# Attention rows: two reciprocals a step, copied to 128 columns and turned by one transposition, in place of one spread per unit

## The chip, the cores and the metric

One core of a Trainium2 chip. The time is device microseconds (us) of one launch; before the change the median of three runs is 2279.63 us (2277.64 to 2280.48). The engines are TensorE (PE; its weight loads PEld), VectorE (DVE), ScalarE (ACT), GpSimd (POOL) and SyncE (SP), each with its own queue, held together by semaphores.

## What is computed

Four layers on 512 tokens of width 1024 (with 256 context tokens in the first two), all in fp32. Five stretches hold an attention; in each a head's output is

```
s = einsum('bqhd,bkhd->bhqk', q, k) * scale          # plus bias or mask
p = softmax(s, axis=-1)
o = einsum('bhqk,bkhd->bqhd', p, v)                  # then times silu(z) in the first two
```

The kernel divides late: it takes exp(s - max) without division, multiplies by the values, and multiplies the 128x128 result by 1/sum, which must then stand along the columns (queries), one value for the 64 partitions of each of a pair's two heads.

## The kernel before, in words

Three attentions share the class `Pairs` (L2190): the latent one (`Latents`, 8 units, 24 steps), the neighbour one (`Neighbours`, 8 units, 32 steps) and the causal one (plain `Pairs`, 8 units, 32 steps). They are what the change touches. The fourth (`Differences`, L2599) overrides the methods concerned.

A **unit** is a pair of heads (a = 0, 1; 64 output partitions each) with a set of blocks of 128 queries; a **step** is one such block t. Neighbour and causal units have four steps; the latent ones alternate between four steps (768 keys) and two (256 keys). In the causal one the steps of a unit have 4, 3, 2 and 1 blocks of 128 keys. Per step s:

- `scores` (L2311): TensorE, one product per head, into PSUM banks 0 to 3.
- `masked` (L2453, with mask) or `maxima` (L2442): VectorE, scaled scores and their maximum; in the masked ones SM has one place per head, so it waits for the exponentials of step s-1.
- `exps` (L2405): ACT, exp with the sum of each query in one column of ATS.
- `turns` (L2327): TensorE transposes the blocks of p in groups of four, banks 4 and 5 by turns.
- copies of the turned blocks to SBUF: by VectorE (L2463) or ACT (L2414), group by group; two places, so the copy of step s waits for the values of step s-2.
- `values` (L2341): TensorE, two heads on 64 columns each, into bank 6. The first of a unit waits for `at_out` of the unit before, since bank 6 is read until then.

Per unit, once its last step's exponentials are there:

- `invert` (L2472): VectorE, one reciprocal over the unit's sums (8 or 4 columns).
- `spread` (L2351): TensorE, right behind the unit's last values. Per step and head a matmul of the reciprocal column, broadcast to 64 columns, with the identity: bank 7 then holds 1/sum along the queries on 64 partitions.
- `finish`: with a gate (latent, neighbour) VectorE multiplies bank 7 by the gate (L2484), then bank 6 by that (L2490; L2548 in the neighbour attention). Without (causal) ACT copies bank 7 to SBUF (L2432), then VectorE multiplies (L2490).

The order on each queue is written out. With lag L (1 latent, 2 neighbour, causal), turn s of the TensorE loop does scores(s), turns(s-L), values(s-L-1), and the spread where that step ends a unit. VectorE in its turn s does finish (of a unit whose last step is s-L-2), masks of s, its copies of s-L, invert (if s-1 ends a unit), then splits for neighbouring stages: `split_rest` (L2586, the low parts of the next pair's queries and keys in the latent attention), `split_lo` (L1302, L1866). ACT does copies of s-L, exps(s), `split_next`, the copy of the rows, `split_hi` (L1297, L1859).

The causal attention's TensorE order is `joined_pe` (L2376), four turns per unit: scores(4k), turns(4k-3), values(4k-4); scores(4k+1), turns(4k-2) and (4k-1), values(4k-3); scores(4k+2) and (4k+3), turns(4k), values(4k-2) and (4k-1), spread; the fourth is empty.

## Time and profile before

| | us |
|---|---|
| median of three runs | 2279.63 |
| the profiled execution, its own time | 2280.26 |
| its span, first to last instruction | 2278.5 |
| TensorE busy | 2207.5 (97%) |
| VectorE busy | 1216.5 (53%) |
| ACT busy | 1018.1 (45%) |
| POOL busy | 382.6 (17%) |
| mean granted TensorE clock, share of full | 0.995 |

How to read the rows: "start us, us, engine line op out<-in xcount [idle before <-releaser]" in a timeline, where PE's fp32 matmuls have two records each and transpositions one; a matmul's duration has its latency in it, so the distance of starts tells what one costs. In the chain of waits each piece is the time that it alone accounts for, from the last instruction backwards. The idle time in brackets is the engine's before that row, with the instruction that ended it. The latent attention lies at about 410 to 546 us of the span, the neighbour one at 862 to 969, the causal one at 1152 to 1226.

### The profile page before, as it was taken

How to read it: one execution, taken by the hardware profiler on the slowest of the kernel's cores; microseconds unless marked ns; L12 is line 12 of the kernel's file. 1: busy time of each engine (PE TensorE's matmuls, PEld its weight loads, DVE VectorE, ACT ScalarE, POOL GpSimd, SP SyncE). 2: the span in 40 equal slices, each digit the busy share in tenths (PEclk: the TensorE clock that was granted, in tenths of full speed). 3: DMA queues.
4: the chain of work that ended last, by engine and by line, in shares of the span. 5: the costliest groups of instructions: out<-in, count | busy, mean ns of one | idle time of the engine just before them, and what ended most of it. 6: DMA issues, size and time to landing. Idle time of an engine off the chain costs nothing.

```text
span 2278.5 us, 32550 instructions
## 1 busy us (share of the span) xinstructions
PE 2207.5 (97%) x12322; PEld 1758.9 (77%) x12322; DVE 1216.5 (53%) x1873; ACT 1018.1 (45%) x1701; POOL 382.6 (17%) x249
## 2 busy tenths in 40 slices
PE   6999999989999999999999999999999999999998
PEld 3998776577778887777877788888888667888886
DVE  6640565564442206744565476664645755666645
ACT  5431557663355426643265433332432764333323
POOL 1342012001232430030002100024200021000243
PEclk9999999999999999999999999999999999999999
DMA  8122241103322212135401322332354013233321
GB/s 312 56 74 88 97 146 21 45 4 137 112 74 63 86 57 79 38 109 148 120 29 38 93 93 93 97 96 93 94 142 124 20 38 93 93 92 96 98 93 46
DMA packets 59152, 200.88 MB, mean 88 GB/s; under 512 B 8140, under 2 KB 8652, under 8 KB 58765
## 3 DMA queue, kind: packets, MB, share of 16 engines
q1 hardware_dynamic: 59020, 199.08, 27.4%
q8 instruction: 89, 1.46, 0.3%
q14 instruction: 43, 0.34, 0.1%
HBM read 187.19 MB, written 2.10 MB: 83 GB/s over the span
## 4 chain that ended last, share of the span: by engine, by line
PE 88%; ACT 5%; DVE 4%; issue 1%; DMA 1%; POOL 0%; SPq 0%; DVEq 0%; ACTq 0%; POOLq 0%
PE PS L935 7%; PE PS L933 7%; PE PS L934 7%; PE PS L3096 4%; PE PS L3094 4%; PE PS L3095 4%; PE PS L2311 3%; PE PS L2341 3%; PE PS L2327 3%; PE PS L1972 3%; PE PS L1126 2%; PE PS L1128 2%; PE PS L1127 2%; PE PS L1932 2%; PE PS L1268 2%; PE PS L1934 2%
## 5 line engine op out<-in xcount | busy, mean ns | idle before, releaser
L933 PE MATMUL PS<-H_HI,W_SPLIT 128*128 128x512 f32 x672 | 265.5, 395 | 0.0
L935 PE MATMUL PS<-H_HI,W_SPLIT 128*128 128x512 f32 x672 | 264.9, 394 | 0.0
L934 PE MATMUL PS<-H_LO,W_SPLIT 128*128 128x512 f32 x672 | 264.6, 394 | 0.0
L519 POOL TENSOR_TENSOR W_SPLIT<-WT,W_SPLIT 128x1024 fp32r<-128x1024 f32 x43 | 104.6, 2434 | 613.1 <-ACT W_SPLIT L508 495.5
L485 ACT ACTIVATE W_SPLIT<-WT 128x1024 fp32r<-128x1024 f32 x80 | 84.8, 1060 | 267.4 <-PE PS L935 267.4
L3444 DVE TENSOR_TENSOR W_SPLIT<-WT,W_SPLIT 128x1024 fp32r<-128x1024 f32 x80 | 98.0, 1225 | 150.2 <-ACT W_SPLIT L485 150.1
L1334 POOL TENSOR_TENSOR OUT_HALF<-WT,OUT_HALF 128x512 fp32r<-128x512 f32 x48 | 71.2, 1487 | 606.1 <-ACT OUT_HALF L1292 606.1
L3430 DVE TENSOR_TENSOR G_LO<-SB,G_HI 128x512 fp32r<-128x512 f32 x43 | 100.4, 2335 | 109.2 <-ACT G_HI L3243 109.2
L934 PEld LDWEIGHTS PS<-H_LO,W_SPLIT 128*128 128x128 f32 x672 | 126.1, 188 | 30.3 <-issue 0.5
L933 PEld LDWEIGHTS PS<-H_HI,W_SPLIT 128*128 128x128 f32 x672 | 126.2, 188 | 29.9 <-issue 0.5
L935 PEld LDWEIGHTS PS<-H_HI,W_SPLIT 128*128 128x128 f32 x672 | 126.2, 188 | 29.7
L3096 PE MATMUL PS<-G_HI,W_SPLIT 128*128 128x512 f32 x344 | 135.2, 393 | 0.0
L3094 PE MATMUL PS<-G_HI,W_SPLIT 128*128 128x512 f32 x344 | 134.8, 392 | 0.1
L3095 PE MATMUL PS<-G_LO,W_SPLIT 128*128 128x512 f32 x344 | 134.2, 390 | 0.0
L1201 DVE TENSOR_TENSOR W_SPLIT<-WT,W_SPLIT 128x1024 fp32r<-128x1024 f32 x42 | 51.4, 1225 | 115.0 <-ACT W_SPLIT L1163 115.0
L2453 DVE CUSTOM_DVE_ANT_0 SB<-PS,SB 128x512 f32<-128x512 f32 (+3 forms) x160 | 78.3, 524 | 60.1 <-PE PS L2311 56.3
L2180 POOL TENSOR_TENSOR W_HALF<-WT,W_HALF 128x512 fp32r<-128x512 f32 x60 | 82.4, 1375 | 164.6 <-ACT W_HALF L2009 164.6
L1163 ACT ACTIVATE W_SPLIT<-WT 128x1024 fp32r<-128x1024 f32 x42 | 44.5, 1060 | 145.9 <-PE PS L1128 98.7
L3241 ACT ACTIVATE W_SPLIT<-WT 128x1024 fp32r<-128x1024 f32 x39 | 41.4, 1061 | 143.0 <-PE PS L3096 143.0
L2327 PEld LDWEIGHTS PS<-SB 128*128 128x128 f32 x640 | 70.7, 142 | 38.0 <-issue 25.8
L2327 PE MATMUL PS<-SB 128*128 128x128 f32 x640 | 90.0, 280 | 9.4 <-ACT SB L2414 7.9
L2414 ACT ACTIVATE SB<-PS 128x512 f32<-128x512 f32 x88 | 49.2, 577 | 98.9 <-PE PS L2327 90.1
(424 smaller groups left out, 5576.4 us busy)
## 6 DMA issues: line engine op xcount, KB each, us to landing
WT<-weights SPq DMA_DIRECT2D x313, 512.0 KB, 3.6
SB<-SB SPq DMA_DIRECT2D x128, 64.0 KB
SB<-weights SPq DMA_DIRECT2D x13, 512.0 KB, 13.5
XT<-tokens SPq DMA_DIRECT2D x8, 768.0 KB, 6.2
SB<-rpb SPq DMA_DIRECT2D x8, 384.0 KB, 3.6
HT<-rpb SPq DMA_DIRECT2D x8, 384.0 KB, 3.8
out<-HT SPq DMA_DIRECT2D x4, 512.0 KB, 2.7
SB<-late SPq DMA_DIRECT2D x1, 1280.0 KB
```

What stands on the lines that cost most here:

```text
L485: act.activation(W_SPLIT[:, s % 2, 0, :], W[:, slot, :], ACT.Copy).then_inc(sem("w_hi"), 1)
L519: g.tensor_tensor(w[:, 1, :], W[:, (g0 + t) % SLOTS, :], w[:, 0, :].bitcast(F32), ALU.subtract).then_inc(sem("w_lo"), 1)
L933: pe.matmul(PS[:, s, :], hi, H_HI[:, c, :], start=(c == 0), stop=False)
L934: pe.matmul(PS[:, s, :], hi, H_LO[:, c, :], start=False, stop=False)
L935: last = pe.matmul(PS[:, s, :], lo, H_HI[:, c, :], start=False, stop=(c == KC - 1))
L2180: g.tensor_tensor(W_HALF[:, h, 1, :], W[:, (self.g0 + w) % SLOTS, h * 512:h * 512 + 512], W_HALF[:, h, 0, :].bitcast(F32), ALU.subtract).t ...
L2327: last = pe.transpose(PS[:, 4 + k % 2, (b - b0) * 128:(b - b0) * 128 + 128], self.p(s, b // nb)[:, (b % nb) * 128:(b % nb) * 128 + 128], I ...
L3094: pe.matmul(PS[:, n, :], hi, ghi, start=first, stop=False)
L3095: pe.matmul(PS[:, n, :], hi, glo, start=False, stop=False)
L3096: last = pe.matmul(PS[:, n, :], lo, ghi, start=False, stop=(u == FC - 1))
L3430: v.tensor_tensor(lo, G[:, t, :], hi.bitcast(F32), ALU.subtract).then_inc(sem("g_lo"), 1)
L3444: v.tensor_tensor(W_SPLIT[:, s % 2, 1, :], W[:, slot, :], W_SPLIT[:, s % 2, 0, :].bitcast(F32), ALU.subtract)\
```

## The change

Each step gets its own reciprocal of two columns (heads 0 and 1), and VectorE copies the two values to a block of 128 columns (64 each) in one of three places of a spare constant area. TensorE turns that block by one transposition into the step's part of bank 7. The transposition of a step stands ahead of its values (in the causal order ahead of the values of that turn), and the first of a unit waits for `at_out` of the unit before. `at_inverted` counts two per step, `at_spread` one. The last product now waits for `at_valued` by itself, since the spread no longer follows the values.

```diff
-            def spread(self, pe, u):
-
-                pe.wait_ge(sem("at_inverted"), self.b["inverted"] + u + 1)
-                for s in range(self.first[u], self.final[u] + 1):
-                    t = self.steps[s][1]
-                    for a in range(2):
-                        last = pe.matmul(self.place(PS[64 * a:64 * a + 64, 7, :], u, t), self.small(32, s, a).broadcast_to([128, 64]),
-                                         self.turned_block(t, IDENT), start=True, stop=True)
-                last.then_inc(sem("at_spread"), 1)
+            def rows(self, s):
+
+                at = con_at + CON["spare"] + 128 * (s % 3)
+                return SB[:, at:at + 128]
+
+            def spread(self, pe, s):
+
+                u, t, _, _ = self.steps[s]
+                pe.wait_ge(sem("at_inverted"), self.b["inverted"] + 2 * s + 2)
+                if s == self.first[u] and u >= 1:
+                    pe.wait_ge(sem("at_out"), self.b["out"] + u)
+                pe.transpose(self.place(PS[:, 7, :], u, t), self.rows(s), self.turned_block(t, IDENT)).then_inc(sem("at_spread"), 1)
...
                     if 0 <= s - self.lag - 1 < self.S:
+                        self.spread(pe, s - self.lag - 1)
                         if s == self.lag + 1 and self.projected:
                             pe.wait_ge(sem("v_out1"), 6)
                         self.values(pe, s - self.lag - 1)
-                        if s - self.lag - 1 in self.final:
-                            self.spread(pe, self.final.index(s - self.lag - 1))
...
-                    for n in ((s - 4,), (s - 4,), (s - 4, s - 3), ())[at]:
-                        if 0 <= n < self.S:
-                            self.values(pe, n)
-                            if n in self.final:
-                                self.spread(pe, self.final.index(n))
+                    here = [n for n in ((s - 4,), (s - 4,), (s - 4, s - 3), ())[at] if 0 <= n < self.S]
+                    for n in here:
+                        self.spread(pe, n)
+                    for n in here:
+                        self.values(pe, n)
...
-                        act.wait_ge(sem("at_spread"), self.b["spread"] + u + 1)
+                        act.wait_ge(sem("at_spread"), self.b["spread"] + self.final[u] + 1)
...
-            def invert(self, v, u):
-
-                v.wait_ge(sem("at_exped"), self.b["exped"] + 2 * self.final[u] + 2)
-                if u >= 2:
-                    v.wait_ge(sem("at_spread"), self.b["spread"] + u - 1)
-                at, n = 8 * (u % 2), len(self.units[u][1])
-                v.reciprocal(ATS[:, 32 + at:40 + at].rearrange("p (a t) -> p a t", a=2)[:, :, 0:n],
-                             ATS[:, 16 + at:24 + at].rearrange("p (a t) -> p a t", a=2)[:, :, 0:n]).then_inc(sem("at_inverted"), 1)
+            def invert(self, v, s):
+
+                u, t, _, _ = self.steps[s]
+                at = 8 * (u % 2) + t - self.cols(u)[0] // 128
+                sums, turned = (ATS[:, base + at:base + at + 8:4] for base in (16, 32))
+                v.wait_ge(sem("at_exped"), self.b["exped"] + 2 * s + 2)
+                v.reciprocal(turned, sums).then_inc(sem("at_inverted"), 1)
+                if s >= 3:
+                    v.wait_ge(sem("at_spread"), self.b["spread"] + s - 2)
+                v.wait_ge(sem("at_inverted"), self.b["inverted"] + 2 * s + 1)
+                v.tensor_copy(self.rows(s).rearrange("p (a n) -> p a n", a=2),
+                              turned.unsqueeze(2).broadcast_to([128, 2, 64])).then_inc(sem("at_inverted"), 1)
...
-                    v.wait_ge(sem("at_spread"), self.b["spread"] + u + 1)
+                    v.wait_ge(sem("at_spread"), self.b["spread"] + self.final[u] + 1)
...
+                v.wait_ge(sem("at_valued"), self.b["valued"] + self.final[u] + 1)
                 self.last_product(v, self.dest(pair)[:, lo:hi], PS[:, 6, 0:hi - lo], self.RT[:, 0:hi - lo]).then_inc(sem("at_out"), 1)
...
-                    if s - 1 in self.final:
-                        self.invert(v, self.final.index(s - 1))
+                    if 0 <= s - 1 < self.S:
+                        self.invert(v, s - 1)
```

## Rows read from the trace of the kernel before

**Rows 1.** The page's chain that ended last, its shares by engine.
```profile
PE 88%; ACT 5%; DVE 4%; issue 1%; DMA 1%; POOL 0%; SPq 0%; DVEq 0%; ACTq 0%; POOLq 0%
```

**Rows 2.** Busy PE, PEld, DVE, ACT, POOL by stretch: neighbour attention, then causal.
```profile
862.00:910.00 48.00, 46.84 (x554) 36.49 (x557) 34.25 (x86) 31.33 (x78) 2.51 (x2) 1.00 0.23 78
1170.00:1220.00 50.00, 50.00 (x499) 35.75 (x500) 37.32 (x122) 34.60 (x108) 0.00 (x0) 1.00 0.01 2
```

**Rows 3.** The list of line L2351, the spread: durations min/median/max in ns.
```profile
L2351 PE MATMUL PS<-SB x352: 272/273/273, 448.8 to 1226.1; 128*64 128x128 f32 x176
```

**Rows 4.** The chain in time, neighbour attention: start us, us, what.
```profile
889.20 1.06 PE PS L2311 x8
890.26 1.03 PE PS L2327 x8
891.29 1.02 PE PS L2341 x16
892.31 0.87 PE PS L2351 x16
```

**Rows 5.** Timeline of one unit of the causal attention.
```profile
1171.99 0.60 ACT L2414 ACTIVATE SB<-PS 128x512 f32<-128x512 f32 x1 [1.25 <-PE PS L2341]
...
1174.08 0.69 DVE L2490 TENSOR_TENSOR SB<-PS,SB 128x512 f32<-128x512 f32 x1 [1.40 <-ACT SB L2432]
...
1174.83 0.85 PEld L2341 LDWEIGHTS PS<-SB 128*64 128x64 f32 x16 [0.17 <-DVE SB L2490]
...
1176.70 0.87 PE L2327 MATMUL PS<-SB 128*128 128x128 f32 x6
...
1177.46 0.69 DVE L2463 COPY SB<-PS 128x512 f32<-128x512 f32 x1 [0.25 <-PE PS L2327]
...
1178.07 0.19 DVE L2472 RECIPROCAL SB<-SB 128x8 f32<-128x8 f32 x1
...
1178.18 0.51 DVE L2453 CUSTOM_DVE_ANT_0 SB<-PS,SB 128x384 f32<-128x384 f32 x1
...
1178.61 0.55 DVE L2453 CUSTOM_DVE_ANT_0 SB<-PS,SB 128x384 f32<-128x384 f32 x1
...
1179.23 0.29 PEld L2311 LDWEIGHTS PS<-SB 64*128 64x128 f32 x2 [0.18 <-DVE SB L2453]
...
1179.64 1.09 PE L2327 MATMUL PS<-SB 128*128 128x128 f32 x8
...
1180.67 0.88 PE L2341 MATMUL PS<-SB 128*64 128x128 f32 x12
...
1181.37 0.60 ACT L2414 ACTIVATE SB<-PS 128x512 f32<-128x512 f32 x1 [1.25 <-PE PS L2341]
```

**Rows 6.** Timeline of VectorE in the differential attention: two small operations, the second waiting.
```profile
1780.67 0.16 DVE L2700 RECIPROCAL SB<-SB 128x1 f32<-128x1 f32 x1
1780.87 0.22 DVE L2702 SCALAR_TENSOR_TENSOR SB<-SB 128x1 f32<-128x1 f32 x1
```

**Rows 7.** Groups by line and shape, VectorE: busy us, mean ns of one | idle.
```profile
L3481 DVE TENSOR_TENSOR SB<-SB 128x128 f32<-128x128 f32 x1 | 0.3, 284 | 0.0
...
L3486 DVE TENSOR_SCALAR SB<-SB 128x1 f32<-128x1 f32 x1 | 0.2, 154 | 0.0
```

**Rows 8.** Timeline of the latent attention where the second pair ends.
```profile
475.82 0.69 DVE L2463 COPY SB<-PS 128x512 f32<-128x512 f32 x1 [2.92 <-PE PS L2327]
...
480.63 0.94 DVE L2586 TENSOR_TENSOR KH_LO<-SB,QK_HI 96x768 fp32r<-96x768 f32 x1
...
481.72 0.36 PE L2594 MATMUL PS<-QK_HI 96*128 96x256 f32 x1 [0.87 <-DVE KH_LO L2586]
```

**Rows 9.** The chain in time at the end of the latent attention's last four-step unit.
```profile
542.41 0.95 issue
...
544.09 0.70 DVE SB L2490
...
544.83 1.09 PE PS L2341 x16
```

More of the change, by code:

```diff
@@ L2224, in __init__ @@
                 for name, n in [("scored", 2 * self.S), ("masked", 2 * self.S), ("exped", 2 * self.S), ("turned", k), ("by_act", a),
-                                ("by_dve", d), ("valued", self.S), ("inverted", self.U), ("spread", self.U),
+                                ("by_dve", d), ("valued", self.S), ("inverted", 2 * self.S), ("spread", self.S),
                                 ("rows", 0 if gate else self.U), ("gated", self.U if gate else 0),
@@ L2400, in exps @@
                 if s == self.first[u] and u >= 2:
-                    act.wait_ge(sem("at_inverted"), self.b["inverted"] + u - 1)
+                    act.wait_ge(sem("at_inverted"), self.b["inverted"] + 2 * self.final[u - 2] + 2)
                 for a in range(2):
```

## The prediction, made before the change was run

> **What bounds the kernel now.** I read the chain of waits first: it runs over TensorE for 88% of the span and over ACT and VectorE for 5% and 4% [rows 1]. So a change that takes work from TensorE and gives work to VectorE is weighed stage by stage: does TensorE have the last word there, or a loop that goes round through VectorE? The table by stretches has VectorE busy 34.3 of 48 us in the neighbour attention and 37.3 of 50 us in the causal one [rows 2]; idle time alone does not say that more work fits.
>
> The list of line L2351 has the old spread: 352 matmul records, two for each of 176 matmuls, from 448.8 to 1226.1 us [rows 3]. Nothing outside the three attentions is touched, and the differential attention has code of its own.
>
> In the neighbour attention the chain is TensorE without a gap: scores 1.06, turns 1.03, values 1.02 us a step, and 0.87 us for a unit's spread [rows 4]. Eight transpositions take as long as 16 records of values: one transposition is 0.109 us (0.87/8), and the two spread matmuls of a step (four records, in pairs side by side) are 0.218. A block's remaining 0.15 us is a boundary; the spread, which follows values of the same shape, shows none.
>
> In the causal attention the chain also names TensorE, but the timeline of one unit shows a closed loop [rows 5]. Times are starts: ACT's copy at 1171.99 waited for the values of step 4k+2; behind it ACT has two exponentials and the copy of the rows, and VectorE's last product starts at 1174.08; the next unit's values wait for it (1174.83, "0.17 <-DVE SB L2490"); scores, turns (1176.70); VectorE's copy waits for these (1177.46); reciprocal (1178.07); two masked maxima (the second 1178.61); the second score of step 4k+7 waits for it (1179.23, "0.18 <-DVE SB L2453"); turns 1179.64; values 1180.67; ACT's copy 1181.37. That is 9.38 us round. The old spread stands outside it: it follows the values that ACT waits for and ends before TensorE comes to the wait for the product. Both ways arrive at 1174.83 together, so whatever lengthens the loop lengthens the unit, and taking the spread out does not shorten it.
>
> **The change, part by part.**
>
> *TensorE.* 176 matmuls go: 88 x 0.218 = 19.2 us. 88 transpositions come: 88 x 0.109 = 9.6 us. They stand ahead of the values, behind the turns, which have their shape, so I add no boundary; a wait inside a turns block adds none either: the eight from 1179.64 to 1180.67 are two groups with waits of their own and lose 0.16 once [rows 5]. If each paid a boundary, that would be 0.15 more a step.
>
> *VectorE.* 24 reciprocals go; 88 reciprocals of 2 columns and 88 copies of 128 columns come, 152 instructions more, the copy waiting for its reciprocal. A reciprocal of one column takes 0.16, and an operation that waits for it starts 0.20 us after it [rows 6]. No copy from SBUF to SBUF is in the trace. From above I take 0.28, an SBUF product of 128x128; from below 0.15, an operation on one column [rows 7]. The next instruction starts some 0.07 before such an end (rows 5: 1177.46 + 0.69, next at 1178.07), so a block of reciprocal and copy holds VectorE 0.20 + 0.21 = 0.41 us (bounds 0.28 to 0.41 with its waits done; I take the upper, since the copy is nearest to the 128-column row). The old one held it 0.11 (1178.07 to 1178.18).
> The Trainium skill, "VectorE: DVE Perf Modes", section "Mode 2×_2P", says that an fp32 copy within SBUF moves two elements a cycle. By that the copy is an estimated 64 cycles at 0.96 GHz, 0.07 us, shorter, and the causal term below 7 x 0.07 = 0.5 us less; no run here shows it.
> The Trainium skill, "Perfetto Trace Analysis", section "Optimizing Scalar/DVE Operations", speaks against the change: some 60 ns of overhead for each VectorE instruction on SBUF, so group. By that the 152 cost an estimated 9 us of VectorE; the rows put a whole small operation at 0.16.
>
> *Neighbour attention* (8 units, 32 steps). TensorE bound: 8 x 0.87 - 32 x 0.109 = -3.5 us. Cover for VectorE: a unit is 3 x 3.11 + 3.98 = 13.3 us; it idles 29% of it, 3.8 us [rows 2], and gets 4 x 0.41 - 0.11 = 1.5. Its copies serve values a step later. Without that cover up to 1.5 us a unit would show. The wait for at_spread ahead of the gate product goes, since the spread is now older than the last values; late next is the product, which waits for at_valued.
>
> *Causal attention* (8 units). On the loop: the transposition for step 4k, with the boundary behind it, between the product and the values, +0.20; the larger VectorE block between 1177.46 and 1178.61, 0.41 - 0.11 = +0.30; the two transpositions for 4k+2 and 4k+3 ahead of the values that ACT waits for, +0.22. Together +0.72 us a unit, hence 10.1. The block of step 4k+2 ahead of the unit's first masks is hidden in the 0.25 us that the copy at 1177.46 idled and in TensorE's own 0.20. Of eight units the first has no product to wait for: 0.11 + 0.30 + 0.22 = +0.6; six rounds of 0.72 are +4.3; at the end the last spread goes and the last block stays, -0.87 + 0.2 = -0.7. Sum +4.2 us. Behind the score that waits (1179.23) are that step's turns, both transpositions, values; behind the values that wait are all scores of the next unit.
>
> *Latent attention* (8 units, pairs of 4 and 2 steps). TensorE and ACT alternate on the chain. Units of 2 steps: 0.44 of spread goes, one transposition of two shows (the other lies in a wait for ACT): -0.33 each, -1.3 for four. First unit of 4: -0.87 + 4 x 0.11 = -0.4. Second and third: the next pair's first score (481.72) waits not for TensorE but for VectorE's split [rows 8]. On the way from its copy at 475.82 it gets two blocks, +0.30 and +0.41, so the unit is +0.7 and +0.1 for a transposition, the third the same less 0.1: +1.5. Fourth: from the end of its values, 542.41, the old chain goes spread, gate product, product, next values at 544.83, 2.42 us [rows 9]; now the gate product is earlier, and 0.3 of latency, 0.70 of product and 0.25 to the values remain: -1.2, with three transpositions -0.8. Sum -1.0 us.
>
> Sum: -3.5 + 4.2 - 1.0 = -0.3. Against the profiled execution (span 2278.5, its own time 2280.26, so 1.8 around it) that is 2280.0. The median of the runs, 2279.63, lies 0.6 lower, so I forecast 2279.3 us. Of SP, POOL and DMA nothing is moved.
>
> **The rivals.**
>
> *TensorE has the last word everywhere* (faster). The loop of the causal attention could loosen, if ACT or VectorE slide ahead when TensorE runs earlier: then 9.6 us net go there as elsewhere, plus 1.2 at the end of the latent attention and less 1.4 for its splits, -9.4: 2270.2. For it: the chain names TensorE all through. Against it: the two waits of 0.17 and 0.18 for VectorE within each unit, in unit after unit.
>
> *Every transposition pays a boundary* (slower). Its own wait, for at_inverted, empties the queue between turns and values: 0.15 us at 32 places in the neighbour attention, 20 in the latent one (four of its 24 lie in waits for ACT) and two on the loop in seven causal units, 66 in all, +9.9: 2289.2. It decides from about 0.07 us each. For it: between blocks TensorE always loses 0.15. Against: the old spread had the same kind of wait and none of it.
> The Trainium skill, "TensorEngine Tiling (Array Packing)", section "Key Properties", says that a change of tiling mode drains the engine; by that the boundary belongs to the change from 128 to 64 columns, which the new order keeps at one. The trace agrees: 0.15 from turns to values, nothing from values to spread.
>
> *The transposition is no cheaper than the pair* (the change does not do what it says): two passes, 0.218 each, give back 9.6 us of TensorE, some 7 of it on the path: 2286. Against: eight turns in 1.03 us.
>
> **How the numbers follow.** Forecast 0.70, TensorE everywhere 0.15, boundary 0.10, two passes 0.05. The forecast's own range is 2275 to 2283.5: the causal term is +2.5 (copy 0.15, splits of the loop absorbed) to +5.5, the neighbour's -3.8 to -2.5, the latent's -3.5 (VectorE's blocks hidden) to +1. A measurement of this kernel can tell about 0.2%, 4.6 us, from no change. Of the 0.70, 0.04 is faster and 0.05 slower. So faster 0.19, same 0.61, slower 0.20. The range takes in the upper half of the first rival (2270.2 gives up a few us where single splits still hold) and the third: 2271.5 to 2286.5; outside are 0.08 below and 0.11 above.
>
> **What would show it.** Right: the neighbour unit falls from 13.3 to 12.9 us with TensorE gapless; the causal unit grows from 9.38 to about 10.1 with TensorE idle for some 1 us ahead of the new transposition, waiting for the last product; 88 transposition records 0.109 apart; a wait for the split at 481.72 that is longer by 0.7 or so. Wrong: a causal unit at 9.0 (first rival), or gaps behind the turns in each step of the neighbour attention (second), or 176 records of the new transposition (third).

## The result, and the profile after

The changed kernel takes 2286.22 us (median of 12 runs, 2279.65 to 2292.91) against 2279.67 us for the kernel before on the same chip (12 runs, 2277.22 to 2283.29): ratio 1.0028, 95% interval 1.002 to 1.0036. Run again later (r11), the same kernel gave 2282.70 against 2278.76 us, ratio 1.0019, interval 1.001 to 1.0028. So it is slower, by some 4 to 6.5 us. The 2286.2 lies outside the forecast's own range (2275 to 2283.5) and just inside the whole one (to 2286.5), which was drawn so wide for two rivals; the 2282.7 of the repeat lies inside both. The forecast was no change.

The profiled execution took 2285.79 us, span 2284.0, 5.5 us more than before. Where they arise is read from the first starts of the lines that begin and end a stage (turns and L1885 for the latent attention, L1972 and L1268 for the neighbour one, turns and L933 for the causal one):

| stage | before, us | after, us | difference | predicted |
|---|---|---|---|---|
| latent attention | 123.94 | 126.00 | +2.06 | -1.0 |
| neighbour attention | 175.01 | 172.66 | -2.35 | -3.5 |
| causal attention | 129.48 | 135.28 | +5.80 | +4.2 |
| the three stretches between and behind | 1427.69 | 1427.74 | +0.05 | 0 |

The prediction had bounds for each: -3.5 to +1 for the latent attention, -3.8 to -2.5 for the neighbour one, +2.5 to +5.5 for the causal one. In this profile all three lie outside.

On the page, the chain's shares have hardly moved; only "issue" goes from 1% to 2% [rows 1]:

```profile
PE 88%; ACT 5%; DVE 4%; issue 2%; DMA 1%; POOL 0%; SPq 0%; DVEq 0%; ACTq 0%; POOLq 0%
```

The table by stretches of the changed kernel shows more (columns as in [rows 2], then the granted clock as a share of full speed, the busy share of the DMA engines, and GB/s; the last row is the middle of the latent attention): in the causal attention TensorE, busy without a gap before, now stands still for 4.5 of 50 us.

```profile
862.00:910.00 48.00, 45.93 (x495) 35.55 (x494) 38.50 (x109) 30.92 (x75) 2.51 (x2) 1.00 0.24 79
1170.00:1220.00 50.00, 45.53 (x388) 30.11 (x384) 39.47 (x147) 32.15 (x98) 0.00 (x0) 1.00 0.01 1
480.00:530.00 50.00, 42.27 (x312) 34.15 (x312) 31.18 (x59) 25.43 (x56) 0.00 (x0) 0.90 0.09 32
```

The list of the new transposition's line (durations min/median/max) has 88 records, one pass each, where the spread had 352 [rows 3]; below it, what TensorE waited for ahead of it, in us and times: seven times VectorE's product L2497, once a causal unit but the first.

```profile
L2356 PE MATMUL PS<-SB x88: 272/273/421, 433.7 to 1230.6; 128*128 128x128 f32 x88
...
  DVE SB L2497: 6.6, 7
```

**Neighbour attention.** The chain in time of the changed kernel, first the start of the stage, then one unit:

```profile
868.52 1.30 DVE SB L2455 x4
869.82 0.61 DVE SB L2465
...
882.40 1.06 PE PS L2311 x8
883.46 1.02 PE PS L2327 x8
884.49 0.11 PE PS L2356
884.60 1.02 PE PS L2341 x16
...
895.25 1.06 PE PS L2311 x8
```

A unit is 895.25 - 882.40 = 12.85 us; TensorE has no gap, the transposition takes 0.11 and the values behind it 1.02 as before [rows 4]. That is the step as predicted. But at the start the turns of the second step come 4.23 us behind those of the first (866.34 and 870.57), where it was 3.32 (864.31 and 867.63). The chain runs over VectorE there, as it did before, and VectorE's masks come late. The timeline at this place, VectorE's first reciprocal and copy and GpSimd's two subtractions (x2, 2.51 us together):

```profile
866.00 2.51 POOL L1334 TENSOR_TENSOR OUT_HALF<-WT,OUT_HALF 128x512 fp32r<-128x512 f32 x2 [8.96 <-ACT OUT_HALF L1292]
867.04 0.16 DVE L2474 RECIPROCAL SB<-SB 128x2 f32<-128x2 f32 x1
867.24 1.36 DVE L2478 COPY SB<-SB 128x128 f32<-128x128 f32 x1
```

This one copy lasts 1.36 us; the other 87 last 0.23. It ends at 868.60, GpSimd at 868.51.

**Causal attention.** Timeline of one unit, to be held against [rows 5]:

```profile
1173.18 0.60 ACT L2416 ACTIVATE SB<-PS 128x512 f32<-128x512 f32 x1 [1.47 <-PE PS L2341]
...
1175.27 0.69 DVE L2497 TENSOR_TENSOR SB<-PS,SB 128x512 f32<-128x512 f32 x1 [0.99 <-ACT SB L2434]
...
1176.11 0.30 PE L2356 MATMUL PS<-SB 128*128 128x128 f32 x1 [0.90 <-DVE SB L2497]
1176.34 1.09 PE L2341 MATMUL PS<-SB 128*64 128x128 f32 x16
...
1178.21 0.88 PE L2327 MATMUL PS<-SB 128*128 128x128 f32 x6
...
1179.58 0.16 DVE L2474 RECIPROCAL SB<-SB 128x2 f32<-128x2 f32 x1
1179.84 0.23 DVE L2478 COPY SB<-SB 128x128 f32<-128x128 f32 x1
1179.98 0.56 DVE L2455 CUSTOM_DVE_ANT_0 SB<-PS,SB 128x384 f32<-128x384 f32 x1
...
1181.08 0.29 PEld L2311 LDWEIGHTS PS<-SB 64*128 64x128 f32 x2 [0.18 <-DVE SB L2455]
...
1182.42 0.38 PE L2356 MATMUL PS<-SB 128*128 128x128 f32 x2
...
1183.44 0.60 ACT L2416 ACTIVATE SB<-PS 128x512 f32<-128x512 f32 x1 [1.47 <-PE PS L2341]
```

ACT's copy comes round after 1183.44 - 1173.18 = 10.26 us, 0.88 more than before. TensorE stands still for 0.90 us ahead of the transposition. The growth sits in three places. From the product to the values it is 1176.34 - 1175.27 = 1.07 us, where it was 0.75: +0.32. From the turns to the second score that waits for VectorE it is 1181.08 - 1178.21 = 2.87 us, where it was 2.53 (1176.70 to 1179.23 in [rows 5]): +0.34. Behind the next turns the two transpositions stand ahead of the values: +0.22. Together that is the 0.88. VectorE's block holds it from 1179.58 to 1179.98, 0.40 us, as taken; but its make-up differs: the copy waits longer for its reciprocal (0.26 from start to start, 0.20 taken) and is itself shorter (0.23, 0.28 taken).

**Latent attention.** Timeline at the second pair, the place of [rows 8]; TensorE's wait is 2.26 us, not 0.87. From VectorE's copy at 475.53 to the split it is 5.55 us, before 4.81: +0.74, the two blocks.

```profile
475.53 0.69 DVE L2465 COPY SB<-PS 128x512 f32<-128x512 f32 x1 [2.82 <-PE PS L2327]
...
481.08 0.95 DVE L2593 TENSOR_TENSOR KH_LO<-SB,QK_HI 96x768 fp32r<-96x768 f32 x1
...
482.18 0.35 PE L2601 MATMUL PS<-QK_HI 96*128 96x256 f32 x1 [2.26 <-DVE KH_LO L2593]
```

And the granted clock: 0.90 from 480 to 530 us (row above). The same stretch of the kernel before:

```profile
480.00:530.00 50.00, 43.61 (x383) 35.57 (x380) 29.81 (x45) 27.94 (x61) 0.00 (x0) 0.97 0.09 33
```

So in the changed kernel TensorE was at the lower of its two levels, 1.2 GHz for 2.4, for some 10 us of this stretch (0.10 x 50 / 0.5), in the kernel before for some 3. It fell at 515.3 us, behind the waits of 0.94 and 1.40 us that ended at 506.9 and 513.4; in the kernel before it fell at 488.0, behind one of 1.04 that ended at 486.1. These waits alone do not decide it: the same kernel's profile in r11 has the same waits (2.26 us ended at 480.6, 1.40 at 511.8) and no fall. TensorE's row there, in the changed kernel and then in r11:

```profile
513.41 0.36 PE L2601 MATMUL PS<-QK_HI 96*128 96x256 f32 x1 [1.40 <-DVE KH_LO L2593]
```

```profile
511.81 0.36 PE L2601 MATMUL PS<-QK_HI 96*128 96x256 f32 x1 [1.40 <-DVE KH_LO L2593]
```

### The profile page after: what moved, and what is told of

Same layout as the page of the kernel before. It is cut to its first block, busy times and chain, and to the rows that moved or that the text cites. A ratio compares the mean times of both kernels' runs of the same rounds, so it can differ in the third digit from the quotient of the medians.

```text
span 2284.0 us, 32284 instructions
## 1 busy us (share of the span) xinstructions
PE 2204.7 (97%) x12058; PEld 1751.4 (77%) x12058; DVE 1240.6 (54%) x2025; ACT 1019.3 (45%) x1701; POOL 382.4 (17%) x249
## 4 chain that ended last, share of the span: by engine, by line
PE 88%; ACT 5%; DVE 4%; issue 2%; DMA 1%; POOL 0%; SPq 0%; DVEq 0%; ACTq 0%; POOLq 0%
PE PS L935 7%; PE PS L933 7%; PE PS L934 7%; PE PS L3101 4%; PE PS L3102 4%; PE PS L3103 4%; PE PS L2311 3%; PE PS L1972 3%; PE PS L2327 3%; PE PS L2341 3%; PE PS L1126 2%; PE PS L1128 2%; PE PS L1127 2%; PE PS L1932 2%; PE PS L1268 2%; PE PS L1934 2%
## 5 line engine op out<-in xcount | busy, mean ns | idle before, releaser
L933 PE MATMUL PS<-H_HI,W_SPLIT 128*128 128x512 f32 x672 | 265.5, 395 | 0.0
L933 PEld LDWEIGHTS PS<-H_HI,W_SPLIT 128*128 128x128 f32 x672 | 126.2, 188 | 30.0 <-issue 0.5
```

The costliest lines, as they stand in the source:

```text
L933: pe.matmul(PS[:, s, :], hi, H_HI[:, c, :], start=(c == 0), stop=False)
```

## The experiments

The table gives, for the profile of each kernel, its stages against the kernel before, the causal unit, and over all its runs the mean granted clock with its extremes. The kernel before had 0.993 to 0.997 and a mean of 0.995 in 106 runs beside these. The ratio is that of the times to the kernel before on the same chip. A single profile can hold a stretch of some 3 us at the lower clock where others have none; it is worth about 1.5 us (in r2 in the neighbour attention, in r4, r7 and r12 at the end of the causal one, in r14 a second one in the latent).

| kernel | latent | neighbour | causal | unit, us | mean clock (range) | ratio (interval) |
|---|---|---|---|---|---|---|
| changed | +2.06 | -2.35 | +5.80 | 10.26 | 0.9931 (0.990 to 0.997) | 1.0028 (1.002 to 1.0036) |
| r1 before | +0.05 | +0.03 | 0.00 | 9.38 | 0.9953 (0.994 to 0.996) | 0.9996 (0.9987 to 1.0005) |
| r2 neighbour only | +0.05 | -0.76 | -0.01 | 9.38 | 0.9948 (0.994 to 0.996) | 0.9987 (0.9978 to 0.9996) |
| r3 latent only | +0.56 | 0.00 | +0.01 | 9.38 | 0.9943 (0.991 to 0.996) | 1.0007 (0.9998 to 1.0016) |
| r4 causal only | +0.03 | +0.01 | +7.32 | 10.26 | 0.9944 (0.993 to 0.995) | 1.0027 (1.0015 to 1.0038) |
| r5 three waits | -0.33 | -3.29 | +3.55 | 9.94 | one run | one run |
| r6 free, late | -0.10 | -3.26 | +1.94 | 9.72 | one run | one run |
| r7 one operation | +2.85 | -1.64 | +10.20 | 10.65 | 0.9950 (all 0.995) | 1.0056 (1.0039 to 1.0073) |
| r8 all | +19.46 | +1.55 | +9.85 | 10.72 | 0.9908 (0.989 to 0.994) | 1.0119 (1.0102 to 1.0136) |
| r9 placed | -0.25 | -3.27 | +1.06 | 9.58 | 0.9956 (0.995 to 0.996) | 0.9990 (0.9981 to 0.9999) |
| r10 neighbour, GpSimd later | +0.08 | -3.26 | +0.01 | 9.38 | 0.9949 (0.994 to 0.996) | 0.9981 (0.9972 to 0.9990) |
| r11 changed again | -0.97 | -3.26 | +5.75 | 10.26 | 0.9948 (0.992 to 0.997) | 1.0019 (1.0010 to 1.0028) |
| r12 block moved | -0.92 | -3.25 | +4.33 | 9.85 | 0.9941 (0.992 to 0.996) | 1.0011 (1.0002 to 1.0020) |
| r13 split first | -0.21 | -3.26 | +5.77 | 10.26 | 0.9952 (0.994 to 0.996) | 1.0014 (1.0005 to 1.0023) |
| r14 before, held | +3.17 | +0.02 | -0.02 | 9.38 | 0.9942 (0.993 to 0.996) | 1.0017 (1.0008 to 1.0026) |
| r15 three kept | -1.78 | -3.27 | -0.45 | 9.31 | 0.9959 (0.995 to 0.997) | 0.9979 (0.9969 to 0.9988) |

**Where the time comes from: one stage at a time.** r1 is the kernel before. r2, r3 and r4 keep the change in one attention and have the old spread and reciprocal in the others:

```
+                kind = {"Latents": "L", "Neighbours": "N", "Pairs": "C"}.get(type(self).__name__, "D")
+                self.by_step = kind not in "LC"      # "NC", "LN"
...
+                        if self.by_step:
                             self.spread(pe, s - self.lag - 1)
```

> The kernel before, unchanged, for the granted clock of each of its runs. In the twelve runs of the changed kernel the time goes with the mean granted clock: 2277.7 us of span at 0.997, 2280.6 at 0.995, 2284 at 0.993, 2286 to 2287 at 0.991, 2290.6 at 0.990. Theory A (a part of the loss is clock that the changed latent attention loses): the runs of the kernel before lie at 0.995 to 0.997, and at an equal clock the changed kernel is only some 2 us slower. Theory B (the clock wanders by itself): the runs of the kernel before spread over 0.990 to 0.997 as well, with the same mean, and the whole 6 us is work.

> The change in the neighbour attention alone. Theory A (three shares that add up: neighbour -2.4, latent +2.0, causal +5.8 in the profiled execution): the span falls by 2.4 us (3.5 of steady gain, less some 1.1 for the first copy of 1.36 us and the end), about 2277 us, ratio 0.999; the first copy takes 1.36 us again, since what holds it up is in this stage. Theory B (the shares hang together, the gain of one stage is given back by a transfer or the clock later): the span stays within 0.5 us of before.

> The change in the latent attention alone. Theory A: the waits of the second and third pair for VectorE's split lengthen (2.3 us ahead of the score that was at 481.7, 1.4 us at the third pair), TensorE's granted clock falls to the lower level for longer in this attention (10 us, not 4) in most runs: mean clock 0.993 or less, time +2 to +3 us, a spread of some 10 us between runs as in the whole change. Theory B (the clock wanders by itself): mean clock as in the kernel before, and the time is +0.5 us or less.

> The change in the causal attention alone. Theory A: a unit takes 10.26 us (9.38 before), the span is +5.8 us, ratio 1.0025, and no clock is lost: the spread between the runs is that of the kernel before. Theory B (the late state of the earlier stages shifts DMA or the clock into this one): a unit at another length, or less than +4 us.

The three differences add up: -0.13%, +0.07% and +0.27% make +0.21%, between the two measurements of the whole (+0.28% and +0.19%). So the shares do not hang together. The causal attention carries the loss. In r4's profile its unit is 10.26 us again; the stage is 7.3 us longer, not 5.8, because the clock fell there once (0.89 from 1220 to 1235 us). In r2 it fell at the start of the neighbour attention (0.91 from 860 to 880 us), which hides 1.6 of the 2.4 us in that one profile; the long copy of 1.36 us was there too. The kernel before keeps 0.994 to 0.996 in r1; the changed kernel's 0.990 to 0.997 and the latent one's 0.991 to 0.996 are wider.

**Three waits, one in each stage.** r5:

```
                     for h in range(2):
+                        if t == 0 and self.att is att_od:
+                            g.wait_ge(sem("at_inverted"), self.att.b["inverted"] + 2)
...
                 if s == self.first[u] and u >= 1:
-                    pe.wait_ge(sem("at_out"), self.b["out"] + u)
+                    if self.gate is None:
+                        pe.wait_ge(sem("at_rows"), self.b["rows"] + u)
+                    else:
+                        pe.wait_ge(sem("at_out"), self.b["out"] + u)
...
+                    self.split_rest(v, s)
                     if 0 <= s - 1 < self.S:
                         self.invert(v, s - 1)
-                    self.split_rest(v, s)
```

> The changed kernel with one edit in each attention, read by stage. Neighbour: GpSimd's two subtractions at 866 to 868.5 start only behind VectorE's first copy. Theory A (the first copy lasts 1.36 us, not 0.23, because GpSimd's instruction, which ends at 868.51, keeps VectorE's copy out of SBUF): the copy takes 0.23 and the stage is 1.1 us shorter, -3.4 against before. Theory B (the first copy is long by itself, or by the weights that a DMA brings in): 1.36 again. Causal: the transposition of a unit's first step waits for ACT's copy of the rows, not for the product. Theory A (it stands on the loop between product and values): the unit falls by 0.23 us from 10.26 to 10.03. Theory B (TensorE comes late to it for another reason): 10.26. Latent: VectorE's split ahead of the reciprocal and the copy. Theory A (the blocks delay the split): the gap ahead of the score of the second pair falls from 2.26 to about 1.5 us, that of the third from 1.40 to 0.6. Theory B (the split is late because ACT's half of it is): no change.

Neighbour: the first copy now takes 0.23 us and the stage -3.29. GpSimd, moved behind it, meets the second copy instead, which takes 0.51. Timeline of GpSimd and of VectorE's two copies in r5:

```profile
864.90 2.50 POOL L1336 TENSOR_TENSOR OUT_HALF<-WT,OUT_HALF 128x512 fp32r<-128x512 f32 x2 [10.49 <-DVE SB L2483]
864.60 0.23 DVE L2483 COPY SB<-SB 128x128 f32<-128x128 f32 x1
866.98 0.51 DVE L2483 COPY SB<-SB 128x128 f32<-128x128 f32 x1
```

The second copy starts at 866.98 and ends at 867.49; GpSimd ends at 867.40. So theory A holds: the wait moves with GpSimd's instruction, from the first copy to the second, and not with the place or the first time. Causal: 9.94 us, 0.32 less, which is the whole growth from product to values (1.07 - 0.75), not only the transposition's 0.23. Latent: the waits fall from 2.26 to 1.85 and from 1.40 to 0.99, by one block of 0.41 each, half of what the theory asked; the block of the step before is still ahead of the split.

**TensorE's part of the causal loop.** r6 has the second edit of r5, and

```
-                    for n in here:
-                        self.spread(pe, n)
+                    if at < 2:
+                        for n in here:
+                            self.spread(pe, n)
                     for n in here:
                         self.values(pe, n)
+                    if at == 2:
+                        for n in here:
+                            self.spread(pe, n)
```

> The changed kernel; in the causal attention the transposition of a unit's first step waits for ACT's copy of the rows and the two of the steps 4k+2 and 4k+3 stand behind these steps' values. Theory A (each piece of TensorE on the loop costs its length): 10.26 - 0.23 - 0.22 = 9.81 us a unit, the rest above 9.38 being VectorE's block and the later start of a TensorE that stood still. Theory B (TensorE's part is hidden, VectorE's block is all of the loss): 10.2 or more.

The products L2504 of two units in its timeline, and the first copy of its neighbour attention with GpSimd's two subtractions:

```profile
1180.07 0.69 DVE L2504 TENSOR_TENSOR SB<-PS,SB 128x512 f32<-128x512 f32 x1 [0.99 <-ACT SB L2441]
1189.79 0.69 DVE L2504 TENSOR_TENSOR SB<-PS,SB 128x512 f32<-128x512 f32 x1 [0.99 <-ACT SB L2441]
862.73 2.60 POOL L1334 TENSOR_TENSOR OUT_HALF<-WT,OUT_HALF 128x512 fp32r<-128x512 f32 x2 [8.95 <-ACT OUT_HALF L1292]
863.96 0.23 DVE L2485 COPY SB<-SB 128x128 f32<-128x128 f32 x1
```

9.72 us a unit: the two late transpositions give 0.22, as predicted. The last two rows were not expected. Nothing of the neighbour attention was edited in r6, yet its copy took 0.23, and GpSimd's pair 2.60 in place of 2.51: this time GpSimd waited. In both traces the copy and GpSimd's second instruction have starts within 3 ns of each other. It is a race that goes either way (r11, r12 and r13: copy 0.23 and GpSimd late; the changed kernel's first profile and r2: copy 1.36), and it is worth 0.9 us of the stage. The recorded starts, at most 4 ns apart in all six, do not tell who will wait.

**VectorE's part.** r7 tried to halve the block with one instruction:

```
-                v.reciprocal(turned, sums).then_inc(sem("at_inverted"), 1)
...
-                v.tensor_copy(self.rows(s).rearrange("p (a n) -> p a n", a=2),
-                              turned.unsqueeze(2).broadcast_to([128, 2, 64])).then_inc(sem("at_inverted"), 1)
+                v.reciprocal(self.rows(s).rearrange("p (a n) -> p a n", a=2),
+                             sums.unsqueeze(2).broadcast_to([128, 2, 64])).then_inc(sem("at_inverted"), 1)
```

> The changed kernel with one instruction of VectorE for each step: the reciprocal reads the two sums as 2 x 64 columns and writes the block of 128, no copy. Theory A (VectorE's block of 0.40 us lies on the causal loop whole, and on the way to the latent attention's splits): with a block of some 0.2 us the causal unit falls by 0.2 to about 10.05, the gap ahead of the second pair's score by 0.4, and the first one of the neighbour attention, which reads SBUF and writes SBUF once, stays short (0.25 us). In all some -3 us against the changed kernel. Theory B (a reciprocal costs in proportion to its columns and is slower than a copy: 0.4 us or more for 128): nothing is gained.

```profile
L2476 DVE RECIPROCAL SB<-SB x88: 935/942/952, 424.5 to 1234.9; 128x128 f32<-128x128 f32 x88
```

The list of its line: a reciprocal of 128 columns takes 0.942 us, one of 2 takes 0.157, so (942 - 157) / 126 = 6.2 ns a column. Theory B was right. It serves as a dose: VectorE is held some 0.4 us longer in each step and the causal unit is 0.39 longer, the wait for the split 0.80 longer (3.06 us), two blocks. r8 (all edits together, on this one operation, and reciprocals a step later) carries the same long instruction into new places and says nothing of the edits:

> All together, and reciprocals of a step one step later, ahead of the copies of the turns instead of behind them. Theory A (nothing of the change is left on a loop): causal unit 9.25 to 9.4 us (9.38 before; the old reciprocal of 0.11 stood on the loop too), neighbour stage -3.4 us, latent stage about -2 us against before: 2273 to 2275 us, ratio 0.997 to 0.998. Theory B (the causal loop has a second part nearly as long, so the unit stays at 9.8 or more): 2278 us or more.

Theory A's numbers did not come. Theory B's bounds are met, but with a block twice as long, so r8 does not decide between them: 10.72 us a unit and +19 us in the latent attention. A large part of the 19 is clock: it is 0.88 from 440 to 570 us, so TensorE is at its lower level for some 31 us of this stage and not for 3, which is worth up to 14 us. r12 moves the block of the changed kernel alone, in the causal attention, and r9 has this, both edits of r6, the split first, and GpSimd behind the third copy:

```
+                    if not self.gate and 0 <= s - 2 < self.S:
+                        self.invert(v, s - 2)
                     if 0 <= s - self.lag < self.S:
                         self.copies_dve(v, s - self.lag)
-                    if 0 <= s - 1 < self.S:
+                    if self.gate and 0 <= s - 1 < self.S:
                         self.invert(v, s - 1)
```

> The changed kernel with copies kept (227 ns), and each piece taken off the loop it lay on. Causal: transposition of a unit's first step behind ACT's copy of the rows, those of 4k+2 and 4k+3 behind values, VectorE's block a step later, ahead of the copy of the turns, where VectorE waits for TensorE for 0.25 us. Latent: split ahead of the block. Neighbour: GpSimd's two subtractions behind the third step's copy. Theory A (of the 0.88 us a unit 0.32 and 0.22 were the transpositions and the rest is VectorE's block): the causal unit falls from 9.72 without the last edit to 9.35 to 9.5. Theory B (the rest is the later start of a TensorE that stood still): 9.7. By A the span is 2278.5 - 3.3 (neighbour) + 0.5 (causal) - 0.3 (latent), about 2275.5, ratio 0.9985; and if the long waits of the latent attention for VectorE are what costs it clock, the mean clock is 0.995 again, else 0.993.

> The changed kernel; only in the causal attention VectorE's reciprocal and copy of a step stand one step later, ahead of the copy of the turns. TensorE's part is as changed. Theory A (VectorE's block costs 0.30 us of each unit's loop by itself): 10.26 falls to 9.9 to 10.0, and the stage by 1.9 us. Theory B (once TensorE's part is on the loop the block matters no more than the 0.14 us that it gave beside the two other edits): 10.1.

The products of two units, in r9 (L2506) and then in r12 (L2497):

```profile
1179.81 0.69 DVE L2506 TENSOR_TENSOR SB<-PS,SB 128x512 f32<-128x512 f32 x1 [1.25 <-ACT SB L2443]
1189.39 0.69 DVE L2506 TENSOR_TENSOR SB<-PS,SB 128x512 f32<-128x512 f32 x1 [1.25 <-ACT SB L2443]
```

```profile
1178.86 0.69 DVE L2497 TENSOR_TENSOR SB<-PS,SB 128x512 f32<-128x512 f32 x1 [1.40 <-ACT SB L2434]
1188.71 0.69 DVE L2497 TENSOR_TENSOR SB<-PS,SB 128x512 f32<-128x512 f32 x1 [1.40 <-ACT SB L2434]
```

By itself the block is worth 10.26 - 9.85 = 0.41 us a unit, its whole length, 0.11 more than theory A's 0.30, which is what the old reciprocal took. Beside the other two edits it gives only 9.72 - 9.58 = 0.14, between the two theories. The 0.20 that r9 has above the old unit is still VectorE's block, as its timeline shows:

```profile
1182.43 0.88 PE L2329 MATMUL PS<-SB 128*128 128x128 f32 x6
...
1183.47 0.68 DVE L2474 COPY SB<-PS 128x512 f32<-128x512 f32 x1
...
1185.16 0.29 PEld L2313 LDWEIGHTS PS<-SB 64*128 64x128 f32 x2 [0.18 <-DVE SB L2464]
```

From the turns to the second score that waits for VectorE it is 2.73 us, 0.20 more than the old 2.53; the other parts of the loop are as they were. VectorE's copy starts 1.04 us behind the turns, where it was 0.76 (1177.46 - 1176.70): the block does not fit into the time in which VectorE waits there, and what sticks out is larger than the old reciprocal that went. So the later start of TensorE (theory B) is not what is left.

**The clock.** r11 repeats the changed kernel; r13 has only the third edit of r5; r14 is the kernel before with a dead instruction ahead of the split:

```
+                if j == 3:
+                    at = con_at + CON["spare"]
+                    v.reciprocal(SB[:, at:at + 192], ONES[:, 0:1].broadcast_to([128, 192]))
                 v.wait_ge(sem("split_hi"), self.hi_at(i, j))
```

> The changed kernel, unchanged, for its granted clock and its first copy. Its first twelve runs had a mean clock of 0.9931 (0.990 to 0.997), the kernel before 0.9949 in 29 runs. Theory A (the changed latent attention loses clock): 0.993 again and a median near 2286 us. Theory B (the low clock of those twelve belonged to that chip or hour; the kernel with even longer waits in the latent attention had 0.995 in four of four): 0.994 to 0.995, and a median of 2282 to 2285 us, the sum of the three stages at an equal clock (+0.2, -2.4 or -3.3, +5.8).

> The changed kernel; only VectorE's split stands ahead of the reciprocal and the copy, which matters in the latent attention alone (gaps ahead of the second and third pair's scores 1.85 and 0.99 us instead of 2.26 and 1.40). Theory A (the waits for VectorE in the latent attention make the granted clock fall for longer in some runs; kernels with waits of 2.26 and 1.40 had mean clocks from 0.990 to 0.997 within one batch, the one with 1.85 and 0.99 only 0.995 and 0.996): all runs at 0.995 or 0.996, median 2.8 us above before. Theory B (the clock has nothing to do with these waits): runs down to 0.992 again.

> The kernel before with one dead reciprocal of 192 columns (by the 943 ns of 128 about 1.4 us) on VectorE ahead of the last split of each of the three later pairs in the latent attention, and nothing of the change. The gap ahead of the second pair's score grows from 0.87 to about 2.2 us, that of the third from nothing to 1.4, as in the changed kernel. Theory A (the waits make the clock fall): single runs at 0.990 to 0.993 and others at 0.997, a wide spread. Theory B: 0.994 to 0.996 as in the kernel before, and some +2 us from the waits themselves.

r11's profile has the latent stage at -0.97 with the same work as the +2.06: the table by stretches has the clock at 1.00 there.

```profile
480.00:530.00 50.00, 42.12 (x353) 34.48 (x354) 31.18 (x58) 26.81 (x58) 0.00 (x0) 1.00 0.09 33
```

In r3 and r6, where that stretch has 0.97 as in the kernel before, the stage is +0.56 and -0.10. So most of the profile's +2.06 is clock, and at an equal clock the changed latent attention is worth -0.1 to +0.6. Over runs, the changed kernel's span goes from 2277 us at 0.997 to 2290.6 at 0.990, some 1.8 us for each 0.001; its first twelve runs had a mean 0.0017 below the repeat's, which would be 3 of the 3.5 us between the two medians. What moves the clock is not settled. For the waits: r13, with them shortened, stays at 0.994 to 0.996 and comes at 2.9 us above the kernel before, near what theory A had. The kernels with the changed latent attention in its first order (changed, r3, r11, r12; 45 runs) each have runs as low as 0.990 to 0.992, those with the split first (r9, r13, r15; 32 runs) none below 0.994, though r9 and r15 differ in other stages too. And r8, whose transpositions wait for VectorE in the latent attention for up to 2.93 us, has the lowest clock of all. Against: r7, with the longest, has 0.995 in four of four; and r14, with waits of 2.07 and 1.20 us put into the kernel before, loses 0.001 of mean clock but does not spread.

**What beats both.**

> The change in the neighbour attention alone, with GpSimd's two subtractions behind the third step's copy, so that no copy finds them in its way. Theory A (the steady gain is all there; the held-up copy took 0.9 back): stage -3.3 us, 2276.5 us, ratio 0.9986. Theory B (VectorE is late at the start for its block in any case): -2.4, as with the copy held up.

> A version from what the runs gave: the change in the neighbour attention, with GpSimd's two subtractions behind the third copy, and in the latent attention with the split first; the causal attention with the old spread, its reciprocal of each unit a step later, ahead of the copy of the turns. Theory A (the old reciprocal of 0.11 us stood on the causal loop, too): the unit falls from 9.38 to 9.27, the stage by 0.7 us; with -3.3 and -0.3 the span is 2274.2, ratio 0.998 or less. Theory B (VectorE then comes to its copy 0.11 later instead): 9.38, and a time as with the neighbour attention alone (0.9981).

r10 is r2 with GpSimd's two subtractions behind the third copy (the first edit of r5 with + 6 for + 2): 2274.92 us, ratio 0.9981. r15 adds the changed latent attention with the split first, and in the causal one the old spread with its reciprocal a step later: 2274.57 us, 0.9979; its unit is 9.31, so the old reciprocal was worth 0.07 on the loop, not 0.11. Both are faster than either kernel, by some 0.2%, and not to be told apart.

## Why the prediction was wrong, step by step

The sum was -0.3 us; the profile gave +5.5. Of the 5.8 between them 1.6 are in the causal attention (two terms too small), 1.6 in the work of the latent attention (a gain that TensorE then waits away; r3 against the forecast, 0.9 by r6), 1.5 more there in the clock, which had no term, and 1.15 in the neighbour attention (0.9 of it one copy that met GpSimd). The first two hang neither on the clock nor on a race. That r11's latent attention has -0.97, the -1.0 of the forecast, is chance: it had no fall of the clock there, and the kernel before had one.

**Neighbour attention, -3.5: right in mechanism, short by what happens once.** The unit is 12.85 us for 12.9, no boundary, VectorE covered. The stage gives -3.26 where the first copy is not held up and -2.35 where it is. That copy was costed at 0.28 at most, without regard to what GpSimd does at that moment. The Trainium skill, "SBUF — State Buffer", section "Who interferes with whom", says that VectorE's copies within SBUF can use the port pair that GpSimd has too, and "Whoever issues first gets the shared pair for the whole instruction; the other fully blocks". The traces agree that the two hold each other up, either way round: 1.36 for 0.23 us in the changed kernel, where the copy ends 0.09 us behind GpSimd, so it waited for the whole instruction; 2.60 for 2.51 in r6. Which of them issues first they are too coarse to show. Read with the two instructions of GpSimd in [rows 2] it would have spoken against the change, by 0.9 us at one place.

**Causal attention, +4.2: the mechanism held, two sizes were off; measured +5.8.** The unit is 0.88 us longer, 0.72 were predicted, and all of the 0.88 is found in the trace and again in the runs. The two transpositions ahead of the values are 0.22, as predicted (r6). VectorE's block is 0.34, for 0.30: r12 gives 0.41 for its whole length, and the old reciprocal was worth 0.07 on the loop (r15), not the 0.11 that it held VectorE. The step that failed most is "the transposition for step 4k, with the boundary behind it": 0.32 in place of 0.20 (r5). One part of that is the sum itself, since the prediction's own 0.109 and 0.15 make 0.26 and not 0.20; the transposition and what follows take 0.23. The other part had no term: the transposition starts 0.84 us behind the product, where the values started 0.75 behind it. Ahead of it stands a wait as an instruction of its own (L2355, in 21 places), since it waits for two semaphores; whether this makes the 0.09 was not tried. The pieces add up only in this order: with all three edits together (r9) the unit is 9.58, not the 9.31 that the single runs would give, since the block then sticks out again. Six rounds are 5.3 instead of 4.3. The first unit is +0.7 (predicted +0.6); the end gave -0.2, not -0.7: the last product comes 0.8 earlier after the one before it, but the stretch from there to the next layer is 0.6 longer.

**Latent attention, -1.0: the splits were right, the two-step units were not.** In r3, at the clock of the kernel before, the parts are: first unit -0.36 (predicted -0.4); from there to the second pair's score +0.84, and one pair on +0.87; the end -0.80. The +0.7 of VectorE's blocks is there (0.74). The wait for the split is not "longer by 0.7 or so" but by 1.39 (2.26 for 0.87): against the stage's start the score comes 0.49 later (482.18 - 422.32 for 481.72 - 422.35), and TensorE is there 0.90 earlier. The step that failed is "-0.33 each, -1.3 for four" of the units of two steps, which measured nothing. The spread of such a unit goes, and the next step's first score starts 5.43 us behind the unit's (453.79 to 459.22), where it was 5.76 (454.17 to 459.93): the 0.33 is there. But that step's second score then waits for ACT's exponentials. Timeline at this score in the changed kernel, with what it waited for, and in the kernel before, where it waited for nothing:

```profile
460.11 0.38 PE L2601 MATMUL PS<-QK_HI 96*128 96x256 f32 x1 [0.27 <-ACT SB L2407]
```

```profile
460.50 0.39 PE L2594 MATMUL PS<-QK_HI 96*128 96x256 f32 x1
```

From the unit's first score that is 6.32 us; before, 6.33. In r3's third pair it is 6.33, before 6.32. The rest of the profile's +2.06 is clock, which no step of the prediction had.

**The rivals.** TensorE with the last word everywhere (2270.2) is out: the causal unit is longer by a loop through VectorE. A boundary at every transposition (2289.2) comes near in time but not in place: none in the neighbour attention. Two passes (2286) has the measured time almost to the point, and that is chance: there are 88 records, 0.11 us each in the chain, and the loss lies elsewhere. The rules cited with the forecast: the estimate by the Trainium skill, "VectorE: DVE Perf Modes", of a copy 0.07 us shorter comes near the record (0.23 for 0.28), and did not matter, since the wait ahead of it took the gain. The estimate of 9 us by the Trainium skill, "Perfetto Trace Analysis", is for the overhead alone; VectorE's busy time rises by 24.1 us in all, from 1216.5 to 1240.6, and no run here parts the overhead from the work.

## What to carry to other kernels

Work taken off a busy engine pays only where that engine has the last word: ask stage by stage, and for each piece that is moved, ask whether it lands between a wait and whom it releases. A small operation that replaces a larger one can cost its full length if it moves from beside a loop onto it; then its place is the first thing to change (behind the values, behind another semaphore, a step later), and if the stage gains nothing, leave the old form there. Where work goes into an idle moment of an engine, look what the engines that can hold it up are doing at that moment.

## What was not expected of the hardware

- A VectorE copy within SBUF and a GpSimd subtraction held each other up wherever they met: the copy's 0.23 us became 1.36 (changed kernel, r2) or 0.51 (r5), or GpSimd's pair took 2.60 for 2.51 (r6). With recorded starts at most 4 ns apart it went either way from profile to profile.
- VectorE's reciprocal costs 6.2 ns a column (0.157 us for 2, 0.942 for 128); a copy of 128 columns takes 0.23.
- One program's mean granted clock ranged from 0.990 to 0.997 within 12 runs, some 13 us of span; its cause stays open.
